# A delta-rule stage with another order of transfers, clears and waits

### Which function is being tuned?

```python
g_cum = jnp.cumsum(g, axis=-1)
decay = jnp.exp(jnp.where(causal, g_cum[..., :, None] - g_cum[..., None, :], -jnp.inf))
m = jnp.where(strict, jnp.einsum('nhcid,nhcjd->nhcij', k_beta, k) * decay, 0.0)
t_inv = lax.linalg.triangular_solve(m + eye, jnp.broadcast_to(eye, m.shape),
                                    left_side=True, lower=True, unit_diagonal=True)
u = t_inv @ (v * beta[..., None])
w = t_inv @ (k_beta * jnp.exp(g_cum)[..., None])
def step(s, xs):
    q_c, k_c, u_c, w_c, qk_c, g_c = xs
    v_new = u_c - w_c @ s
    o_c = (q_c * jnp.exp(g_c)[..., None]) @ s + qk_c @ v_new
    g_last = g_c[..., -1:]
    s = s * jnp.exp(g_last)[..., None] + jnp.einsum(
        'nhck,nhcv->nhkv', k_c * jnp.exp(g_last - g_c)[..., None], v_new)
    return s, o_c
```

### What was edited?

Of the constants, only the rates are loaded ahead of the sample's `ba`, which waits for its own clear alone. The first keys wait for the clears of the sample's key, of `q` and of `gate`, and no longer for all zeros. The old state and two constants are loaded in the third turn of SyncE's loop, and TensorE waits for the state where the sample uses it. The values (`kv`) of the sample and of three chunks are requested in the ninth turn of the loop instead of after it (the sample's: in the fourth turn); the sample's solved block is stored and reloaded inside the loop. VectorE casts `later` after the logits and clears the old state of the prompt and `x` after the scales; ScalarE waits for the constants after its first exponentials.

```diff
@@ -1303,7 +1303,10 @@
         L, M = ([st.psum(f"{s}{n}", [P, H, P]) for n in range(2)] for s in "LM")
         key_in, kv_in = ([st.sem(f"{s}{b}") for b in range(5)] for s in ("key_in", "kv_in"))
         q_in, gate_in = ([st.sem(f"{s}{b}") for b in range(4)] for s in ("q_in", "gate_in"))
-        const_in, ba_in, state_in, const_set = (st.sem(s) for s in ("const_in", "ba_in", "state_in", "const_set"))
+        const_in, ba_in, ba_cleared, state_in, const_set = (st.sem(s) for s in (
+            "const_in", "ba_in", "ba_cleared", "state_in", "const_set"))
+        rate_in, key_cleared = st.sem("rate_in"), st.sem("key_cleared")
+        x_set = st.sem("x_set")
         zeros_set, cleared = st.sem("zeros_set"), st.sem("cleared")
         block_stored, s_block_stored = [st.sem(f"block_stored{n}") for n in range(NGROUP)], st.sem("s_block_stored")
         block_in, s_block_in = [st.sem(f"block_in{n}") for n in range(NGROUP)], st.sem("s_block_in")
@@ -1339,11 +1342,10 @@
         @block.sync
         def _(sp):
             sp.dma_start(ba[:, 0:NCH], vb_dram[0:SEQ, SBW:].rearrange("(j p) c -> p j c", p=P)).then_inc(ba_in, 16)
-            for dst, src in ((rate, rate_dram), (out_w, out_w_dram), (same_block, same_block_dram)):
-                sp.dma_start(dst[:], src).then_inc(const_in, 16)
-            sp.wait_ge(const_set, 1)
+            sp.dma_start(rate[:], rate_dram).then_inc(rate_in, 16)
+            sp.wait_ge(ba_cleared, 1)
             sp.dma_start(ba[0:TS, NCH], vb_dram[SEQ:, SBW:]).then_inc(ba_in, 16)
-            sp.wait_ge(zeros_set, 1)
+            sp.wait_ge(key_cleared, 1)
 
             def tokens(j):
                 return (slice(SEQ, T), slice(0, TS)) if j == SAMPLE else (slice(j * P, (j + 1) * P), slice(0, P))
@@ -1404,23 +1406,28 @@
             for n in range(ALL + 3):
                 if n < ALL:
                     load_key(ORDER[n])
-                if n == 0:
+                if n == 2:
+                    for dst, src in ((out_w, out_w_dram), (same_block, same_block_dram)):
+                        sp.dma_start(dst[:], src).then_inc(const_in, 16)
                     sp.dma_start(state[:, 1], state_dram.rearrange("h k v -> k h v")).then_inc(state_in, 16)
+                if n == GROUP:
+                    sp.wait_ge(zeros_set, 1)
+                    load_kv(SAMPLE)
+                    for j in range(3):
+                        load_kv(j)
                 if n >= 3:
                     j = ORDER[n - 3]
                     store_blocks(j)
                     if j == SAMPLE:
-                        load_kv(SAMPLE)
                         sp.wait_ge(s_block_stored, 16)
                         sp.dma_start(s_blk[:].rearrange("h i c -> h (i c)"), s_block).then_inc(s_block_in, 16)
                     elif j % GROUP == GROUP - 1:
                         load_blocks(j // GROUP)
-            for j in range(3):
-                load_kv(j)
-            sp.wait_ge(s_solve_done, 1)
-            sp.dma_start(s_solved, s_x[:].rearrange("h c i -> h (c i)")).then_inc(s_solve_stored, 16)
-            sp.wait_ge(s_solve_stored, 16)
-            sp.dma_start(y_s[0:TS, :, 0:TS], s_solved.rearrange("h (c i) -> c h i", i=TS)).then_inc(y_s_in, 16)
+                    if j == GROUP + 1:
+                        sp.wait_ge(s_solve_done, 1)
+                        sp.dma_start(s_solved, s_x[:].rearrange("h c i -> h (c i)")).then_inc(s_solve_stored, 16)
+                        sp.wait_ge(s_solve_stored, 16)
+                        sp.dma_start(y_s[0:TS, :, 0:TS], s_solved.rearrange("h (c i) -> c h i", i=TS)).then_inc(y_s_in, 16)
             store_solved(0)
             for j in range(2):
                 load_y(j)
@@ -1445,8 +1452,10 @@
 
         @block.gpsimd
         def _(pool):
-            for s in (key[:, 4], kv[:, 4], q[:], gate[:]):
-                pool.memset(s, 0.0)
+            pool.memset(key[:, 4], 0.0)
+            pool.memset(q[:], 0.0)
+            pool.memset(gate[:], 0.0).then_inc(key_cleared, 1)
+            pool.memset(kv[:, 4], 0.0)
             for s in (y_s[:], y2[:], yt32[:], y[:]):
                 pool.memset(s, 0.0)
             for s in (yt64[:], r32[:]):
@@ -1470,7 +1479,7 @@
                     pool.drain()
                 del left[:n]
 
-            pool.wait_ge(const_set, 1)
+            pool.wait_ge(x_set, 1)
             pool.wait_ge(block_in[1], 16)
             solve_on(11)
             for j in range(NCH - 3):
@@ -1482,9 +1491,7 @@
         @block.tensor
         def _(pe):
             ident = consts["ident"]
-            pe.wait_ge(const_in, 16 * 3)
             pe.wait_ge(rates_set, 1)
-            pe.wait_ge(state_in, 16)
             sums = lambda b: L[b][:].rearrange("p h c -> p (h c)")[:, 0:ALL * H]
             pe.matmul(sums(0), consts["upto"][:], g[:].rearrange("p j h -> p (j h)"), start=True, stop=True)
             pe.matmul(sums(1), ones[:], g[:].rearrange("p j h -> p (j h)"), start=True, stop=True).then_inc(gc_summed, 1)
@@ -1573,6 +1580,7 @@
                 elif step in ("old0", "old1"):
                     if j == SAMPLE:
 
+                        pe.wait_ge(state_in, 16)
                         dve("scores", ORDER[-1])
                     if last not in (None, SAMPLE):
 
@@ -1609,8 +1617,6 @@
         @block.scalar
         def _(act):
             nc.scalar.preload_act_table_set("natural_log_exp_and_others")
-            act.wait_ge(const_in, 16 * 3)
-            act.wait_ge(const_set, 1)
             act.wait_ge(logits_set, 1)
 
             nc.scalar.activation(beta[:], beta[:], ACT.Exp, scale=-1.0)
@@ -1628,6 +1634,7 @@
             nc.scalar.activation(to_last[:], to_last[:], ACT.Exp)
             nc.scalar.activation(eg_last[:], eg_last[:], ACT.Exp).then_inc(egc_set, 1)
             act.wait_ge(egc_set, 1)
+            act.wait_ge(const_set, 1)
             pe = lambda s, j: act.wait_ge(pe_step, at_pe[s, j])
             dve = lambda s, j: act.wait_ge(dve_step, at_dve[s, j])
             group = 0
@@ -1695,26 +1702,22 @@
         @block.vector
         def _(dve):
             tt = dve.tensor_tensor
+            dve.memset(ba[:, NCH], 0.0).then_inc(ba_cleared, 1)
             dve.memset(ones[:], 1.0)
             dve.memset(eps[:], EPS)
-            for s in (state[:, 0], ba[:, NCH], ss[:], x[:], s_x[:]):
-                dve.memset(s, 0.0)
-            dve.drain()
-            for n in range(NGROUP):
-                dve.memset(x[:, n].rearrange("p c i -> p (c i)")[:, 0::BLK + 1], 1.0)
-            dve.memset(s_x[:].rearrange("p c i -> p (c i)")[:, 0::TS + 1], 1.0)
+            dve.memset(ss[:], 0.0)
             dve.tensor_copy(ident_r[:], consts["ident"][:])
             dve.tensor_copy(from_here[:], four(consts["from_here"][:]))
-            dve.tensor_copy(later[:], four(consts["later"][:]))
-            dve.drain()
-            dve.sem_inc(const_set, 1)
-            dve.wait_ge(const_in, 16 * 3)
+            dve.wait_ge(rate_in, 16)
             dve.wait_ge(ba_in, 32)
             dve.tensor_copy(beta[:], ba[:, :, 0:H])
             dve.tensor_copy(log_beta[:], ba[:, :, 0:H])
             tt(g[:], ba[:, :, H:], rate[:, H:].rearrange("p (c h) -> p c h", c=1).to_broadcast([P, ALL, H]), ALU.add)
             dve.drain()
             dve.sem_inc(logits_set, 1)
+            dve.tensor_copy(later[:], four(consts["later"][:]))
+            dve.drain()
+            dve.sem_inc(const_set, 1)
 
             dve.wait_ge(logits_exp, 1)
             dve.tensor_scalar(beta[:], beta[:], 1.0, None, ALU.add)
@@ -1743,7 +1746,14 @@
             dve.sem_inc(gc_set, 1)
             dve.wait_ge(egc_set, 1)
             dve.scalar_tensor_tensor(k_scale[:], k_scale[:], -1.0, beta[:], ALU.mult, ALU.mult)
+            for s in (state[:, 0], x[:], s_x[:]):
+                dve.memset(s, 0.0)
             dve.drain()
+            for n in range(NGROUP):
+                dve.memset(x[:, n].rearrange("p c i -> p (c i)")[:, 0::BLK + 1], 1.0)
+            dve.memset(s_x[:].rearrange("p c i -> p (c i)")[:, 0::TS + 1], 1.0)
+            dve.drain()
+            dve.sem_inc(x_set, 1)
             pe = lambda s, j: dve.wait_ge(pe_step, at_pe[s, j])
             act = lambda s, j: dve.wait_ge(act_step, at_act[s, j])
 
```

### What did one profiled run look like?

One profiled execution on the slowest core, in us unless ns is written; L12 is line 12 of the kernel. 1 busy time (PEld: TensorE's weight loads), 2 busy tenths in 40 slices (PEclk: granted clock), 3 DMA queues, 4 the chain that ended last, 5 costly groups with the idle time before them and its releaser, 6 DMA issues. The chain is left out here.

```text
span 1267.2 us, 19613 instructions; the slowest of 8 cores (1243.8 to 1267.2 us)
## 1 busy us (share of the span) xinstructions
PE 1054.8 (83%) x7284; PEld 894.1 (71%) x7284; DVE 642.6 (51%) x1354; ACT 567.5 (45%) x1142; POOL 343.0 (27%) x366
## 2 busy tenths in 40 slices
PE   0899799986999999379999999387389995689996
PEld 0899799986988989244444444186278885689996
DVE  3886101131456554447877787426434542455663
ACT  3443100131455464448777777242235553344433
POOL 2452000002112210059888887400235000000000
PEclk9999899997999999769999999688679997798898
DMA  5343211352021210284646442045324421825441
GB/s 148 101 127 86 93 50 51 121 156 93 21 100 34 103 47 31 108 272 141 213 136 227 135 153 68 9 93 130 107 60 106 93 45 34 284 103 180 152 151 35
DMA packets 123128, 139.22 MB, mean 110 GB/s; under 512 B 38538, under 2 KB 98954, under 8 KB 121114
## 3 DMA queue, kind: packets, MB, share of 16 engines
q1 hardware_dynamic: 111082, 93.20, 25.7%
q0 software_dynamic: 9216, 33.56, 7.9%
q10 hardware_dynamic: 2736, 11.21, 2.3%
HBM read 112.95 MB, written 24.99 MB: 109 GB/s over the span
## 5 line engine op out<-in xcount | busy, mean ns | idle before, releaser
L275 PE MATMUL projg_acc<-xh,projg_w_hi 128*128 128x412 f32 (+2 forms) x352 | 123.8, 352 | 11.7 <-POOL projg_w_lo L309 11.7
L309 POOL TENSOR_TENSOR projg_w_lo<-projg_w_raw,projg_w_hi 128x1024 fp32r<-128x1024 f32 x12 | 37.9, 3159 | 325.7 <-ACT projg_w_hi L305 325.7
L276 PE MATMUL projg_acc<-xl,projg_w_hi 128*128 128x412 f32 (+2 forms) x352 | 122.0, 347 | 0.0
L277 PE MATMUL projg_acc<-xh,projg_w_lo 128*128 128x412 f32 (+2 forms) x352 | 122.0, 347 | 0.0
L275 PE MATMUL proj_acc<-xh,proj_w_hi 128*128 128x412 f32 (+2 forms) x256 | 85.4, 334 | 13.8 <-DVE proj_w_lo L309 13.8
L844 PE MATMUL attn_z<-attn_sp,consts 128*128 128x258 f32 (+2 forms) x256 | 90.9, 438 | 0.0
L277 PE MATMUL proj_acc<-xh,proj_w_lo 128*128 128x412 f32 (+2 forms) x256 | 85.0, 332 | 0.0
L276 PE MATMUL proj_acc<-xl,proj_w_hi 128*128 128x412 f32 (+2 forms) x256 | 85.0, 332 | 0.0
L275 PE MATMUL finish_acc<-finish_xn_hi,finish_w_hi 128*128 128x266 f32 x256 | 77.6, 303 | 4.8 <-DVE finish_xn_lo L2013 4.8
L817 POOL TENSOR_TENSOR attn_acc<-attn_acc,attn_sp 128x516 f32<-128x516 f32 (+1 forms) x60 | 77.0, 1283 | 12.5 <-DVE attn_sp L1169 8.7
L239 PE MATMUL rows_acc<-rows_hi,xh 128*128 128x260 f32 x272 | 79.6, 293 | 0.4 <-DVE rows_lo L252 0.4
(11 more groups left out here) (312 smaller groups left out, 2764.8 us busy)
## 6 DMA issues: line engine op xcount, KB each, us to landing
finish_w_raw<-in_w_finish SPq DMA_DIRECT2D x48, 512.0 KB, 3.6
tmp_gdn_kv<-projg_y ACTq DMA_DIRECT2D x8, 1028.0 KB, 5.4
proj_w_raw<-in_w_proj SPq DMA_DIRECT2D x16, 512.0 KB, 5.4
gdn_kv<-tmp_gdn_kv SPq DMA_DIRECT2D x16, 512.0 KB, 4.8
rows_x<-in_x SPq DMA_DIRECT2D x15, 512.0 KB, 4.6
projg_w_raw<-in_w_gdn SPq DMA_DIRECT2D x12, 512.0 KB, 3.4
out_vb<-rows_out SPq DMA_DIRECT2D x16, 260.0 KB, 4.8
out_k<-proj_out SPq DMA_DIRECT2D x4, 1028.0 KB, 4.8
```

Of the source, the lines that this page charges most:

```text
L275: pe.matmul(out, w_hi(c), x_hi(c), start=(c == 0), stop=False)
L276: pe.matmul(out, w_hi(c), x_lo(c), start=False, stop=False)
L277: mm = pe.matmul(out, w_lo(c), x_hi(c), start=False, stop=(c == KC - 1))
L309: eng.tensor_tensor(self.lo[:, n % self.splits], self.raw[:, n % self.raws], self.hi[:, n % self.splits].bitcast(F32), ALU.subtract).then_ ...
```

### How fast was the old version?

| | |
|---|---|
| median of 3 runs | 1264.36 us (1264.24 to 1344.17) |
| the profiled execution | 1269.0 us, span 1267.2 us (core 2) |
| spans of the 8 cores | 1243.8 to 1267.2 us |
| TensorE, weight loads, VectorE, ScalarE, GpSimd busy | 83%, 71%, 51%, 45%, 27% of the span |
| first transfer of `gdn` issued | 811.54 us from the span's start |

### Faster or slower?

Change in run time: -0.72%.

The changed kernel takes 1255.03 us (1253.78 to 1256.33), the kernel before 1264.64 us: a ratio of 0.9928, interval 0.9916 to 0.994, or 9.6 us less. The change of time is as forecast; the sum behind it has one term badly sized, as the trace shows. Ratios, and means over executions, leave out those in which the cores of one die ran some per cent longer at a lower granted clock.

What follows compares the result with a forecast made beforehand. The delta rule's start was taken as one chain that no other stage overlaps, so time saved there comes off the total: 7.1 - 4.5 + 6.8 = 9.4 us off 1264.4, forecast 1255 us, 8 in 10 between 1249 and 1262.

Steps and rivals of the forecast that it cites:

- The front: Start of the delta rule: rates reach VectorE 3.4 us sooner, TensorE's wait for the old state goes (3.7 us); 7.1 us gained.
- The cleared tiles: Before the first score: the memsets moved behind the rates fit into VectorE's idle time.
- The kv loads ahead of the blocks: Before the solve: four kv loads (1.5 MB) queue ahead of the last keys and group 0's block stores; 4.5 us lost.
- The free queue behind the solve: After the solve: the solved group is stored at 906.6, not 913.36, and TensorE has blocks at 914.2; 6.8 us gained.
- The sum: Whole kernel: 7.1 - 4.5 + 6.8 = 9.4 us off 1264.4.
- The way to the other side: Delta rule: kv transfers hold back keys and blocks some 10 us, the round-trip stall starves scores; gains eaten, 1267 us.

Runs made afterwards that it cites:

- the second measurement: The changed kernel, unedited, timed again beside the kernel before and the kernel with only the front's changes, on one chip: ratio 0.9927 to the kernel before.

### Why was the prediction right in time, and which step missed?

**The main cause.** The time came off because TensorE's first sums no longer wait for rates that were requested late and for an old state that only the sample needs. They begin 8.15 us after the stage's first transfer instead of 14.98. With these changes of the front alone the solve started 6.8 us sooner, and the kernel took 5.2 and 6.6 us less in two measurements, of the 9.6 and 9.2 us that the whole change brought. With the moves of the kv loads and of the sample's solved block alone, the kernel took the time of the kernel before (ratio 1.0014, interval 0.9987 to 1.004), since they delay the solve by about what they save behind it. On top of the front they add some 3 us: on one chip the spans of the eight cores average 1255.4 us before, 1249.7 with the changes of the front and 1246.4 with the whole change.

**The front, forecast 7.1 us: right.** It was made of 3.4 us for rates that arrive sooner and 3.7 us for the state. On the profiled core VectorE had the rates 3.6 us sooner and finished them 3.2 us sooner, and TensorE's wait behind the finished rates fell from 3.75 us to 0.08. The first sums came 6.8 us sooner on the median core. The solve came 6.8 us sooner in one profile of the front's changes alone and 5.1 in the other. The cleared tiles did fit into VectorE's idle time: 4.13 us of it were left.

**The kv loads ahead of the blocks, forecast a loss of 4.5 us: this step failed by its size.** The charge was the time that SyncE needs to issue them, 4.69 us. They delayed the start of the solve by 7.7 us (48.33 us after the first transfer with the front alone, 56.06 with the whole change), by 5.1 us in a second pair of profiles (50.05 and 55.12), and by 6.9 us on the kernel before (55.14 and 61.99). What the charge left out stands behind those 4.69 us. The four block stores issued next took 3.73 us instead of 1.93, so that SyncE came to the next key load 8.98 us after the last one, where it otherwise takes 2.45: 6.5 us late. The key then landed 3.9 us after its issue, as keys ahead of the kv loads did, so its own transfer added nothing. TensorE idled for 6.05 us and came back at a granted clock of 0.50 instead of 1.00, which made its next eight products 0.9 us longer (2.05 us instead of 1.13). The page "DMA: Bandwidth & Descriptors" of the Trainium skill, in its section on queues, rings and completion order, says of the transfers that one engine issues: "On each SDMA engine descriptors are consumed in ring order". The trace agrees: the first block store behind the kv loads landed at 853.4, right behind the kv load that landed at 853.0, 5.4 us after its issue.

So the prediction had the solve start 2.5 us sooner, and it started 0.9 us later on the median core of one profile and at the same time in the other (55.12 against 55.14); the 7 us of the front were gone there.

**The free queue behind the solve, forecast a gain of 6.8 us: right.** From ScalarE's turn of the solved group to TensorE's use of it the median core took 15.5 us before and 8.7 after, which is 6.8 less. But the cause was put on SyncE, behind both the kv loads and the sample's round trip, and the weights of the two differ. With the front's changes and the round trip moved, but the kv loads left after the loop, the stretch still took 14.1 us, and the two stores of the solved group took 6.4 and 6.0 us to land behind 1.5 MB of kv.

**The sum.** Forecast: 7.1 - 4.5 + 6.8 = 9.4 us. Measured at TensorE's first use of the solved blocks, on the median core: 108.63 - 102.75 = 5.9 us, the terms 6.8 - 7.7 + 6.8 to a rounding. The stage as a whole became 5.7 us shorter, and 6.0 in the second profile. The time of the slowest core fell by 9.6 and 9.2 us. So 3 to 4 us lie outside the accounted terms, and the forecast's nearly exact figure of 1255 us is partly luck: the term that was too small was made up for by something that it didn't contain. These 3 to 4 us are not in the last stage, whose code is the same. There the median core took 1.5 us less, but cores 0 to 3 of the one profile of the kernel before ran that stage at a granted clock of 0.86 to 0.88 and took 187.6 to 191.5 us; its cores 4 to 7, at 0.92 to 0.93, took 181.7 to 185.7, and the eight of the changed kernel, at 0.91 to 0.93, took 182.3 to 186.1. Nor are they in the slowest core alone, since the mean of the eight spans, over the executions of the second measurement, fell by 9.0 us (1255.4 to 1246.4). Where they arise stays open.

**The way to the other side, forecast 1267 us with the gains eaten: half of it happened.** The kv loads did hold back keys and blocks, and did eat the front's gain up to the solve. From the first kv load's issue to the last of their landings that the trace shows it was 9.7 us, about the 10 that had been put down for them. The other half, scores that starve between VectorE's eliminations, did not: 38.0 us from the solve's start to the turn, as before. It did appear, at 1.7 us, when the kv loads were put among the eliminations (39.7 us).

**What the change left.** The same kernel with the four kv loads five turns later in SyncE's loop, where VectorE is already solving, started the solve at 49.16 us, had the solved blocks at 97.64 us and the last stage at 250.05 us, 5 us ahead of the changed kernel; it took 0.9907 of the time before (interval 0.9871 to 0.9943). The two kernels were not timed side by side, and by the times alone their difference is not shown.

### What carries over to other kernels?

A large load in a shared queue is not charged by its own issue alone. Here 4.69 us of issuing put the next key load 6.5 us behind, because the small stores between them were issued more slowly too, and the engine that waited came back at a lower clock. So look at when the next small transfer that somebody waits for is issued and when it lands. Such loads cost little where the engine that sets the pace has work of its own meanwhile (here a 6.8 us wait of TensorE cost VectorE 1.6 us), and their whole delay where that engine stands on the same chain (here 5.1 to 7.7 us). And when two moves of one change act on one chain, each is run alone: one of them was worth 5 to 7 us and the other, by itself, nothing that could be measured, which the total couldn't show.

### What did the runs show that was not expected?

- Undoing the wait for the sample's round trip gave back 1.8 us, not 3 or 5: the 512 KB stores issued sooner took 6.4 and 6.0 us to land instead of 2.7 and 3.6. A wait can cover a queue that is full anyway.
- A key of 256 KB that was issued 6.5 us late cost more than that: the granted clock was 0.70 over the idle stretch and 0.50 behind it, and the eight products took 2.05 us instead of 1.13.
- The front's start comes in steps. First sums come at 8.15 us on some cores and at 9.47 to 10.64 us on others, in the same kernel; in the first profile of the whole change it was 8.15 on all eight. It goes by the arrival of the rates: over the 48 cores of the six profiles with the new front, the sums began at 8.15 to 8.17 us wherever VectorE had the rates by 4.30 us, at 9.47 to 9.51 where it had them between 4.36 and 5.45, and at 10.64 where it had them at 6.06 and 6.27. Why a delay of 0.1 us can cost 1.3 stays open.
